# The front of a decoder layer redone: norm by a diagonal product, forget logits in column groups, both gates' exponentials before logarithms, biases split later

**Profile.** The page is one execution under the profiler, slowest core; times in us unless marked ns, Lnnn a source line. Parts: engine busy times, 40 slices in busy tenths (PEclk is TensorE's granted clock), DMA queues, the critical chain, the costliest instruction groups (busy, mean ns, idle before and its releaser), DMA issues.

```text
span 1091.4 us, 12351 instructions
## 1 busy us (share of the span) xinstructions
PE 1013.0 (93%) x4859; PEld 421.6 (39%) x4859; DVE 311.1 (29%) x615; ACT 154.8 (14%) x281; POOL 44.2 (4%) x102
## 2 busy tenths in 40 slices
PE   6999999999999999999999999999999999989986
PEld 5888754333333333233333333333333333323332
DVE  3775424222222222111222222222222222111223
ACT  4522231111110111000111111111111011100112
POOL 6131100000000000000000000000000000000000
PEclk9999999999999999999999999999999999998998
DMA  9943577999999999999999999999999999999993
GB/s 286 360 130 116 193 273 296 412 414 425 428 428 428 429 428 428 429 428 429 427 429 428 428 430 426 430 428 428 429 428 430 428 428 429 428 428 427 427 424 165
DMA packets 48729, 422.52 MB, mean 387 GB/s; under 512 B 10050, under 2 KB 21314, under 8 KB 23010
## 3 DMA queue, kind: packets, MB, share of 16 engines
q1 hardware_dynamic: 44848, 421.57, 93.1%
q10 hardware_dynamic: 3858, 0.63, 0.4%
HBM read 421.14 MB, written 1.05 MB: 387 GB/s over the span
## 4 chain that ended last, share of the span: by engine, by line
DMA 49%; PE 46%; DVE 2%; ACT 1%; issue 1%; ACTq 0%; POOL 0%; SPq 0%; DVEq 0%; POOLq 0%
DMA w_ring<-in_w_dram 49%; PE psum L1522 21%; PE psum L1543 7%; PE psum L1279 5%; PE psum L1401 3%; PE psum L1565 2%; PE psum L1489 1%; PE psum L1301 1%; PE psum L1504 1%; PE psum L1264 1%; PE psum L1323 1%; PE psum L1497 0%; PE psum L1574 0%; PE psum L1516 0%; PE psum L1480 0%
## 5 line engine op out<-in xcount | busy, mean ns | idle before, releaser
L1522 PE MATMUL psum<-w_ring,arena 128*64 128x512 f32 x1992 | 447.8, 597 | 53.0 <-DMA w_ring<-in_w_dram 52.0
L1522 PEld LDWEIGHTS psum<-w_ring,arena 128*64 128x64 f32 x1992 | 138.5, 137 | 343.4 <-issue 231.5
L1543 PE MATMUL psum<-w_ring,arena 128*64 128x512 f32 x1024 | 226.8, 595 | 2.4 <-ACT arena L739 0.5
L1113 DVE TENSOR_SCALAR arena<-psum 128x512 f32<-128x512 f32 x31 | 21.5, 692 | 640.8 <-PE psum L1522 640.8
L1543 PEld LDWEIGHTS psum<-w_ring,arena 128*64 128x64 f32 x1024 | 71.5, 137 | 137.0 <-issue 131.4
L748 ACT ACTIVATE arena<-arena 128x512 f32<-128x512 f32 x31 | 19.6, 631 | 509.8 <-DVE arena L1113 509.8
L1130 DVE TENSOR_TENSOR h<-h,psum 128x1024 f32<-128x1024 f32 x62 | 72.5, 1209 | 5.5 <-PE psum L1565 5.5
L1565 PE MATMUL psum<-arena 64*128 64x512 f32 x248 | 63.4, 631 | 0.0
L1489 PE MATMUL psum<-xn,arena 128*64 128x512 f32 x248 | 58.5, 592 | 0.0
L1279 PE MATMUL psum<-arena,w_ring 128*128 128x256 f32 x224 | 50.3, 382 | 0.0
L752 ACT ACTIVATE arena<-psum 128x512 f32<-128x512 f32 x32 | 19.1, 597 | 216.6 <-PE psum L1543 216.6
(11 more groups left out here) (266 smaller groups left out, 581.6 us busy)
## 6 DMA issues: line engine op xcount, KB each, us to landing
w_ring<-in_w_dram SPq DMA_DIRECT2D x182, 2048.0 KB, 24.2
w_ring<-in_w_dram SPq DMA_DIRECT2D x15, 1024.0 KB, 6.7
w_ring<-in_w_in_dram SPq DMA_DIRECT2D x11, 1024.0 KB, 13.4
w_ring<-in_w_out_dram SPq DMA_DIRECT2D x4, 1024.0 KB, 9.6
arena<-in_w_dram SPq DMA_DIRECT2D x2, 2048.0 KB, 12.5
h<-in_x_dram SPq DMA_DIRECT2D x2, 512.0 KB, 4.7
arena<-in_w_dram SPq DMA_DIRECT2D x1, 1024.0 KB, 7.3
out_dram<-xn SPq DMA_DIRECT2D x2, 512.0 KB, 2.6
```

The source lines that it names most:

```text
L1113: dve.tensor_scalar(glu, pairs[:, :, 0], LIMIT, None, ALU.min).then_inc(glu_ready, 1)
L1522: last = pe.matmul(psum[g * SLOTS:(g + 1) * SLOTS, 3 + q, :], xe[:, k, :], w[:, g * F + q * 512:g * F + (q + 1) * 512], start=False, stop= ...
L1543: last = pe.matmul(psum[g * SLOTS:(g + 1) * SLOTS, 5, :], actT[:, k % 4, (k // 4) * SLOTS:(k // 4 + 1) * SLOTS], w2_ring[:, b, k, g * 512: ...
```

**Timings so far.**

- time, median of 3 runs: 1090.17 us (1089.49 to 1091.42)
- profiled execution: 1093.08 us, its span 1091.4 us
- TensorE (PE) busy: 1013.0 us, 93%
- VectorE (DVE), ScalarE (ACT), GpSimd (POOL) busy: 311.1, 154.8, 44.2 us
- chain that ended last, by engine: DMA 49%, PE 46%, DVE 2%
- memory rate, slices 1 to 8 of 40 (27.3 us each): 286, 360, 130, 116, 193, 273, 296, 412 GB/s
- memory rate, slices 9 to 39: 414 to 430 GB/s
- granted TensorE clock, mean: 0.993
- PE busy between 46.7 and 127.0 us: 80.28 of 80.30 us

**Task.**

```python
def rmsnorm(x, g):
    y = x * lax.rsqrt(jnp.mean(x * x, axis=-1, keepdims=True) + RMS_EPS)
    return y * g
...
proj = rmsnorm(h, norm_mix) @ w_in      # columns: fq fk fv ff gq gf gi gg pu
logf = jax.nn.log_sigmoid(ff + b_f)     # forget gate, 8 heads; c = cumsum(logf)
...
# recurrence: gate fl = gf, lower bound lb
logf = jnp.logaddexp(jnp.log(lbf), jnp.log1p(-lbf) + jax.nn.log_sigmoid(fl))
kk = (1.0 - lbf) * jax.nn.sigmoid(-fl)
a = jnp.cumsum(chunks(logf), axis=3)    # in chunks of 64 tokens
...
def moe(h, w_router, b_router, w1, b1, w2, b2):
    hh = xb @ w1[e] + b1[e]             # b1: 32 x 2048
    act = glu * jax.nn.sigmoid(SWIGLU_ALPHA * glu) * (lin + 1.0)
    return act @ w2[e] + b2[e]
```

**Modification.**

- The normalised input is no longer made. VectorE makes a 128x128 diagonal matrix of the inverse roots, and TensorE multiplies the raw input by it, which transposes and scales in one product. Signals come for each pair of chunks, and the first projection waits for each chunk of `hT` alone.
- The forget logits come after the first projection slot: the weight is 32 columns wide, the 8 chunks go to four groups of 32 output rows (column groups of TensorE), and one more product with a 0/1 matrix adds the four groups and repeats the result, after the second slot.
- ScalarE's first table is loaded with an Exp on a small tile before the input is there, and its three small loads are issued by SyncE instead.
- The exponentials of both gates are put ahead of the logarithms. exp of log-sigmoid is worked out as a product, (1 + exp(-|x|)) times exp(-clipped min(x, 0)), and the forget gate's logarithm and scan come behind the recurrence's scan.
- `b1` is loaded once, in four column quarters on 128 partitions, behind the blocks of `w_in`, split in slots 11 to 14, and brought into its place by twelve copies from on-chip memory to on-chip memory that SyncE issues before the second-layer weight loads.

```diff
@@ -118,7 +119,9 @@
             return v
-        wff = spare[:, 0:KC * P].rearrange("p (k n) -> p k n", n=P)
+        wff = spare[:, 0:KC * 32].rearrange("p (k n) -> p k n", n=32)
+        ff_sum = spare[:, 256:256 + P]
+        ff_ones = spare[:, 384:416]
         lvl_mask = spare[:, 1024:1536].bitcast(BF16).rearrange("p (l n) -> p l n", n=P)
...
@@ -151,18 +154,22 @@
         ff_t = scratch[:, 5888:6144]
+        ff_part = scratch[:, 4608:4864]
+        rstd_diag = scratch[:, 5376:5632].rearrange("p (c n) -> p c n", c=TC)
         win_a = scratch[:, 6144:6656].rearrange("p (a b) -> p a b", a=2)
         win_b = scratch[:, 6656:7168].rearrange("p (a b) -> p a b", a=2)
         win_inv = scratch[:, 7168:7680].rearrange("p (a b) -> p a b", a=2)
         hg_o = scratch[:, 7680:8192]
-        b1_tmp = scratch[0:3 * E, 6144:8192]
         ones_row = scratch[0:1, 1024:1280]
-        ffb_row = scratch[0:1, 1280:1408]
+        ffb_row = scratch[0:1, 1280:1312]
         ffb_in_row = scratch[0:1, 1408:1416]
         wff_cols = scratch[:, 1536:1600].rearrange("p (k h) -> p k h", k=KC)
         xflat = xn[:, :, :].rearrange("p c n -> p (c n)")
         fox_p = xflat[:, 0:768].rearrange("p (a b) -> p a b", a=2)
         fox_o = xflat[:, 768:1792].rearrange("p (g n) -> p g n", g=2)
+        b1_quarters = gain_b[:, 0:512]
+        b1_split = [v.bitcast(BF16) for v in (gain_b[:, 512:768], gain_b[:, 768:1024], xflat[:, 1792:2048])]
         fox_sq = gfT.rearrange("p a t -> p (a t)")
...
@@ -310,12 +319,15 @@
                 sp.dma_start(h[:, c, :], x_v[:, c, :]).then_inc(x_in[c], 16)
+            sp.dma_start(first_gain, norm_mix[0].rearrange("(k p) -> p k", p=P), allow_slow_non_contiguous=True
+                         ).then_inc(mixgain_in, 16)
             for n, (_, c0, _) in enumerate(BLOCKS):
                 sp.dma_start(block_sb(n), w_in_v[:, :, c0:c0 + BN]).then_inc(block_in[n], 16)
                 if n == 0:
-                    for part in range(3):
-                        sp.dma_start(b1_tmp[E * part:E * part + E, :], b1[0]).then_inc(b1_in, 16)
+                    sp.dma_start(wff_cols, w_in_v[:, :, FF_COL:FF_COL + FOX_H]).then_inc(ff_in, 16)
+                    sp.dma_start(ffb_in_row, b_fox_f).then_inc(ff_in, 16)
+            for q in range(4):
+                sp.dma_start(b1_quarters[E * q:E * q + E, :], b1[0, :, q * 512:(q + 1) * 512]).then_inc(b1_in, 16)
             sp.wait_ge(proj_done, 3)
...
@@ -341,6 +353,11 @@
             sp.dma_start(w1_early[2], w1_v[1, :, 1, 0, :]).then_inc(early_in[2], 16)
+            sp.wait_ge(b1_part, 3)
+            for part in range(3):
+                for q in range(4):
+                    sp.dma_start(b1_parts[E * part:E * part + E, q * 512:(q + 1) * 512],
+                                 b1_split[part][E * q:E * q + E, :]).then_inc(b1_rows, 16)
             sp.wait_ge(hgT_mm, 1)
...
@@ -582,33 +598,19 @@
                 act.wait_ge(act_chain, done[0])
-            act.dma_start(first_gain, norm_mix[0].rearrange("(k p) -> p k", p=P), allow_slow_non_contiguous=True
-                          ).then_inc(mixgain_in, 16)
-            act.dma_start(wff_cols, w_in_v[:, :, FF_COL:FF_COL + FOX_H]).then_inc(ff_in, 16)
-            act.dma_start(ffb_in_row, b_fox_f).then_inc(ff_in, 16)
+            act.wait_ge(pool_chain, 1)
+            act.activation(rowsum, neg_half, ACT.Exp)
             for c in range(TC):
                 act.wait_ge(x_in[c], 16)
                 act.activation(xn[:, c, :], h[:, c, :], ACT.Square, accum_out=ss[:, c:c + 1]).then_inc(sumsq, 1)
             act.dma_start(lbraw, hgrn_lb[0].rearrange("(c p) -> p c", p=P), allow_slow_non_contiguous=True).then_inc(lb_in, 16)
-            act.wait_ge(xT_done, TC)
             act.wait_ge(mixgain_in, 16)
-            for k in range(4):
-                ins = act.activation(hT[:, k, :], psum[:, 2 + k // 2, (k % 2) * T:(k % 2 + 1) * T], ACT.Copy,
-                                     scale=first_gain[:, k:k + 1])
-                if k % 2:
-                    ins.then_inc(hT_ready, 1)
-            act.wait_ge(b1_in, 48)
-            act.activation(b1_parts[:, :], b1_tmp, ACT.Copy).then_inc(b1_part, 1)
-            act.wait_ge(ff_z, 1)
-            link(act.activation(ff_t, fox_l, ACT.Abs))
-            link(act.activation(ff_t, ff_t, ACT.Exp, scale=-1.0))
-            act.activation(ff_t, ff_t, ACT.Ln, bias=1.0).then_inc(ff_ln, 1)
-            act.wait_ge(b1_rest, 1)
-            for part in (1, 2):
-                act.activation(b1_parts[E * part:E * part + E, :], b1_tmp[E * part:E * part + E, :], ACT.Copy
-                               ).then_inc(b1_part, 1)
+            for k in (0, 1, 4, 5):
+                if k % 2 == 0:
+                    act.wait_ge(xT_done, k // 2 + 1)
+                act.activation(hT[:, k, :], psum[:, 2 + k // 2, (k % 2) * T:(k % 2 + 1) * T], ACT.Copy,
+                               scale=first_gain[:, k:k + 1]).then_inc(hT_act, 1)
             act.dma_start(mix_gain[:, 0:4], fox_gain[0].rearrange("(c p) -> p c", p=P), allow_slow_non_contiguous=True).then_inc(small_in, 16)
...
@@ -661,15 +663,27 @@
                     link(act.activation(hg_t, gfT.rearrange("p a t -> p (a t)"), ACT.Abs))
-                    link(act.activation(hg_t, hg_t, ACT.Exp, scale=-1.0))
-                    act.activation(hg_t, hg_t, ACT.Ln, bias=1.0).then_inc(hg_ln, 1)
-                    act.wait_ge(hg_karg, 1)
+                    act.activation(hg_t, hg_t, ACT.Exp, scale=-1.0).then_inc(hg_fun, 1)
+                    act.wait_ge(hg_arg, 1)
+                    act.activation(hg_e[:, 1, :], hg_k, ACT.Exp, scale=-1.0).then_inc(hg_fun, 1)
+                    act.wait_ge(ff_z, 2)
+                    link(act.activation(ff_t, fox_l, ACT.Abs))
+                    link(act.activation(ff_t, ff_t, ACT.Exp, scale=-1.0))
+                    act.wait_ge(hg_fun, 1)
+                    act.activation(hg_a, hg_t, ACT.Ln, bias=1.0).then_inc(hg_fun, 1)
+                    act.wait_ge(hg_arg, 2)
+                    act.activation(hg_e[:, 1, :], hg_e[:, 1, :], ACT.Ln).then_inc(hg_fun, 1)
+                    act.activation(ff_t, ff_t, ACT.Ln, bias=1.0).then_inc(ff_ln, 1)
+                    act.wait_ge(hg_arg, 3)
                     act.activation(hg_k, hg_k, ACT.Exp).then_inc(hg_kexp, 1)
-                    act.wait_ge(hg_targ, 1)
-                    act.activation(hg_t, hg_t, ACT.Exp).then_inc(hg_tln, 1)
-                    act.wait_ge(hg_targ, 2)
-                    act.activation(hg_t, hg_t, ACT.Ln).then_inc(hg_tln, 1)
+                if s == SLOT_B1:
+                    act.wait_ge(b1_in, 64)
+                    act.activation(b1_split[0], b1_quarters, ACT.Copy).then_inc(b1_part, 1)
+                if s == SLOT_B1 + 2:
+                    act.wait_ge(b1_rest, 1)
+                    act.activation(b1_split[1], b1_quarters, ACT.Copy).then_inc(b1_part, 1)
                 if s in SLOT_HEAD:
...
@@ -705,6 +719,7 @@
             act.wait_ge(h1_ready, 1)
+            act.wait_ge(b1_rows, 12 * 16)
             act.activation(xn[:, 0, :], h[:, 0, :], ACT.Square, accum_out=ss[:, 0:1]).then_inc(sumsq2, 1)
...
@@ -812,40 +827,22 @@
             dve.memset(ones_row, 1.0)
+            dve.wait_ge(ident_ready, 1)
+            link(dve.tensor_reduce(ff_ones, ident[:, :].rearrange("p (b j) -> p j b", j=32), AX, ALU.add))
+            dve.tensor_copy(ff_sum.rearrange("p (b j) -> p b j", j=32), ff_ones.unsqueeze(1).to_broadcast([P, 4, 32]))
             for c in range(TC):
                 dve.wait_ge(rstd_ready, c + 1)
-                dve.tensor_scalar(xn[:, c, :], h[:, c, :], rstd[:, c:c + 1], None, ALU.mult).then_inc(xn_ready, 1)
+                dve.tensor_scalar(rstd_diag[:, c, :], ident[:, :], rstd[:, c:c + 1], None, ALU.mult).then_inc(diag_ready, 1)
+            dve.wait_ge(mixgain_in, 16)
+            for k in (2, 3, 6, 7):
+                if k % 2 == 0:
+                    dve.wait_ge(xT_done, k // 2 + 1)
+                dve.tensor_scalar(hT[:, k, :], psum[:, 2 + k // 2, (k % 2) * T:(k % 2 + 1) * T],
+                                  first_gain[:, k:k + 1], None, ALU.mult).then_inc(hT_dve, 1)
             dve.wait_ge(ff_in, 32)
-            for q in range(4):
-                dve.tensor_copy(wff[:, :, 32 * q:32 * q + FOX_H], wff_cols)
-                ins = dve.tensor_copy(ffb_row[:, 32 * q:32 * q + FOX_H], ffb_in_row)
-            ins.then_inc(wff_ready, 1)
-            dve.wait_ge(xT_done, TC)
-            dve.wait_ge(mixgain_in, 16)
-            for k in range(4, KC):
-                ins = dve.tensor_scalar(hT[:, k, :], psum[:, 2 + k // 2, (k % 2) * T:(k % 2 + 1) * T],
-                                        first_gain[:, k:k + 1], None, ALU.mult)
-                if k % 2:
-                    ins.then_inc(hT_ready, 1)
-            dve.wait_ge(b1_part, 1)
-            dve.tensor_tensor(b1_tmp, b1_tmp, b1_parts[:, :], ALU.subtract).then_inc(b1_rest, 1)
-            dve.wait_ge(ff_done, 1)
```

(104 more changed lines are left out.)

**Outcome.** The edit saved 0.51% of the run time.

The changed kernel takes 1085.22 us (median of 5 runs, 1083.55 to 1085.48) against 1090.17 us (median of 5, 1089.48 to 1091.42): 4.95 us less. The ratio of the runs is 0.9949 with a 95% interval of 0.9938 to 0.9959. The prediction was 1085.8 us with a range of 1083.0 to 1088.8. The profiled execution took 1084.35 us, with a span of 1082.6 us.

What follows compares the result with a forecast made beforehand. TensorE was taken to set the time at the front. An earlier gate block and a shorter gate chain, less 0.45 us for the summing product, summed to 3 to 5.5 us earlier: 1085.8 us, range 1083.0 to 1088.8.

Steps and rivals of the forecast that it cites:

- The front sets the time, and the end shifts with it: Start of kernel: TensorE sets the time; later loads are released by its progress, so the gain passes on whole.
- Start and length of the diagonal products: TensorE's front: 16 products start near 7.4 us and take 6.6 us in place of 3.65, ending near 14.2.
- The first projection slot at 4.5 to 6.5 us: After the diagonal products: 6.5 us at slow pace, about 4.5 if TensorE quickens; gate block finished near 24 to 25.7.
- Column groups side by side in 1.5 us: Forget logits behind the first projection slot: the column groups run side by side, estimated at 1.5 us.
- The summing product: Product that adds the logits' four column groups: gives back 0.45 us of the gain.
- The gate chain shortened by 2.5 to 3.5 us: Gate block to scan's end: fewer table loads save 2.5 to 3.5 us; about 1 us left after the forget scan.
- the wait of 0.79 us: TensorE's idle time before the first level product: the shorter gate chain is enough to end it.
- The count of three table loads before: Ahead of the recurrence's scan: one table load of 1.28 us instead of three.
- The biases go where engines have slack: Split and copies of `b1` in their new place: no gain or cost entered in the sum.
- The sum of 3 to 5.5 us: Whole kernel: all terms together make it 3 to 5.5 us earlier, passed on whole to the end.

**Why the prediction was right, and which of its steps missed.**

The main cause: the projections of the first block no longer stand behind the forget logits, and the split of `b1` no longer stands between that block and the gate's scan. (TensorE projects in slots, two for each block of weights; the first block feeds the gate of the recurrence, and the first level product is TensorE's first product that needs the gate's result.) Measured by taking each away from the changed kernel, which is at 0.9949 of the kernel before: with the logits put back ahead of the projections the kernel is at 0.9975 (2.8 us of the gain gone), with the early split of the biases put back at 0.9984 (3.8 us gone). They are not separate sums. With the biases back, TensorE reaches the first level product no later than in the changed kernel and then waits 4.07 us for VectorE; the early projections are worth their time only if the gate keeps up.

The steps of the prediction, one by one:

- The front sets the time, and the end shifts with it: right. In the first traces of the two kernels the lead is 6.81 us at the first level product, 6.82 at the first second-layer product of the experts, and 6.96 at 719 us. From the first second-layer product to the end of the profiled execution it took 904.1, 902.9 and 903.0 us in three executions of the kernel before and 902.2 in the changed one.
- Start and length of the diagonal products (near 7.4, 6.6 us): measured 6.94 and 6.69. The length was scaled from the slow pace of the logits, 0.41 us for 256 columns, and came out in this trace alone; in three executions of kernels with the same front it was 5.2 to 5.4 us.
- The first projection slot at 4.5 to 6.5 us: this step missed. It took 3.6 us, all at the fast pace, and the gate block was ready at 22.3 in place of 24 to 25.7. The estimate held TensorE's pace to be slow until about the time at which it had risen in the one trace at hand (21 us), and that time is not the same in every execution. The 16 diagonal products took 6.69, 5.43, 5.27 and 5.21 us in four executions, and bias row and logits of the kernel before took 7.75, 7.7 and 4.2 us in three.
- Column groups side by side in 1.5 us: right, 1.54 us with the bias row. The summing product took 0.43 us (0.45 forecast).
- The gate chain shortened by 2.5 to 3.5 us, about 1 us of it left behind the forget scan, the wait of 0.79 us gone: the numbers were right (3.3 us; 0.9 us; no wait), but the reading was not. With the old order of exponentials and logarithms put back, the first level product again had no wait, with 0.05 us to spare, and came 26.50 us after the first slot's start, against 26.45. Of the shorter chain to the scan only 0.6 us was left at the level product, and TensorE did not need it. What kept the chain out of TensorE's way was the removal of the bias split: with the split back TensorE waited 4.07 us. The count of three table loads before was also short: the trace has four (at 30.02, 31.96, 33.91 and 36.64), of which the third lies beside VectorE's work.
- The biases go where engines have slack: true of their new place (the second-layer loads kept their lead of 6.8 us), but their leaving the old place was not counted as a gain, and with the rest of the change in place it is worth 3.8 us. The old split fitted in the kernel before for two reasons. ScalarE was done with it at 28.72, just as the gate block was ready; with the earlier projections the block is ready near 20.6 and would be taken only at 22.4. And VectorE, with the split until 32.5, was not needed by the old gate order before 33.9; the new order needs it within 1 us of the block and would wait for it until 26.0. So part of the 3.8 us is harm that the split does to the new gate order: with the split, the old order and the normalised rows back together, TensorE waited 2.25 us and not 4.07, and the kernel took 1087.25 us.
- The sum of 3 to 5.5 us: the traces show 6.8, the medians 4.95. The trace of the kernel before is of a late rise of the pace, which two of its three profiled executions have; against the third, in which the pace rose before the logits, the changed kernel leads by 3.7 us at the first level product. That the stated time came out within 0.6 us is in part luck: the first slot was faster than forecast, and the median of the kernel before is 2.9 us under the execution on which the sum rests. That the moment of the rise makes up this difference is likely and not shown, as the changed kernel's own trace has the slowest diagonal products of four executions (6.69 us) and still ends 0.9 us under its median.

The sum had the diagonal as an added cost, but what no step weighed is that without it the change gains more. With the normalised rows and the transposes put back and all else kept, the kernel is at 0.9923 (0.9906 to 0.9941) of the kernel before, 1082.82 us, and the first slot starts at 10.9 in place of 13.5. The diagonal brings TensorE in 0.5 us earlier and adds 1.6 to 3.0 us of products (5.21 to 6.69 against 3.65). The intervals of the two kernels just overlap, so the sign is likely and the size is open: 2.4 us in the medians, and at the first second-layer product 2.1 us against the changed kernel's trace and 0.8 us against the kernel with the old gate order, whose diagonal products were quicker. The effect of the early table load was not isolated: it is in every one of these kernels, and the first squaring starts at 4.32 in place of 5.53, where it now waits for the input.

In one unchanged kernel the pace had risen before 14.0 us in one execution and rose at about 21 us in two. The Trainium skill, "TensorE: Matmul & The Clock Gate", section "What's actually happening", has the point of transition vary by 500 ns either way, depending on where the first matmul falls. The traces agree that it varies; the spread here, some 7 us, is far wider, and its cause is open.

**What to carry to other kernels.**

Before work is moved ahead on the bottleneck engine, list what its next consumer's engines do at the new, earlier time: here the old split of the biases, 1.7 us of delay on ScalarE and 3.6 us of VectorE work beside the gate, takes 3.8 us of the gain back. Work that feeds nothing until later (small logits, splits of constants) goes behind the first large product, not ahead of it. And where a sum rests on TensorE's pace in the first 20 us, profile several executions: one trace is one draw, worth up to 3.5 us.

**What the runs showed of the hardware that was not expected.**

- After a wait of 1.91 us TensorE went on at the fast pace (3.72 us for 16 records), after one of 4.07 us it went on at a granted clock of 0.50 for some 5 us. After 2.25 us it ran its 1.16 us of level products fast and dropped to 0.51 then. Near 160 us, behind waits of 0.31 and 0.85 us, ten records took 2.40 us in seven executions and 4.0 to 4.1 us in two, with a granted clock of 0.70 and 0.85 between 160 and 165 us.
- In the slow stretch at the start of the kernel before the profile's granted clock reads 1.00, though a record of 256 columns takes 0.41 us there and 0.23 us later. The same reading is 0.50 in the slow stretch after the wait of 4.07 us. At the front the records' own pace has to be read, not the clock.
